# Softmax attention with the values as stationary weights and two heads side by side in one bank

## What was changed

The values become the stationary weights (128x64) and the turned probabilities stream (128 columns). The result is then turned: 64 values on partitions, 128 queries in columns. Two heads of a pair alternate, tile by tile; one writes partitions 0 to 63 of a bank and the other 64 to 127, in alternating matmuls, once both have their probabilities. When the four tiles of a pair are done, an engine copies the bank to SBUF (`oT`; ScalarE in mla and dsa, VectorE in nsa), TensorE turns it back with four transposes into another bank, and VectorE divides and writes both heads. `pT` has three slots in place of two. In nsa the first pair still multiplies each unit by itself. The calls that made low parts of the queries come one step earlier in dsa, since two heads now start together.

```diff
-    units = [(h, t) for h in range(len(heads)) for t in TILE_ORDER]
+    PAIR = 2 * TT
+    units = [(h + b, t) for h in range(0, len(heads), 2) for t in TILE_ORDER for b in range(2)]
+    new_head = [u % PAIR < 2 for u in range(len(units))]
     U = len(units)
+    single = 0 if guest is None else PAIR
+    slots = [u % 2 if u < single else (u - single) % 3 for u in range(U)]
+    before = [max([v for v in range(u) if slots[v] == slots[u]], default=None) for u in range(U)]
+    outs_at = [u + 1 if u < single else u - u % 2 + 2 for u in range(U)]
...
+            wT, oT = sb("pT", [P, 3, SEQ]), sb("oT", [P, SEQ])
+            pT = [wT[:, i, :] for i in range(3)]
         else:
             p, tmp = guest.p, guest.o
-        pT = sb("pT", [P, 2, SEQ])
+            wT, oT = sb("pT", [P, 2, SEQ]), guest.spare[:, 0, :]
+            pT = [wT[:, 0, :], wT[:, 1, :], guest.spare[:, 1, :]]
...
+            def last_of_pair(u):
+                return 0 <= u < U and u % PAIR == PAIR - 1
+
+            def keep_outs(engine, copy, u):
+                if u == PAIR - 1 and guest is not None:
+                    guest.wait_spare(engine)
+                if u >= PAIR:
+                    engine.wait_ge(outs_turned, u // PAIR)
+                engine.wait_ge(outs, u + 1)
+                copy(oT[:], c.ps[:, 6, :]).then_inc(outs_kept, 1)
...
+                    u = i - 6
+                    if last_of_pair(u):
+                        pe.wait_ge(outs_kept, u // PAIR + 1)
+                        if u >= PAIR:
+                            pe.wait_ge(kept, u // PAIR * 2)
+                        elif front is not None:
+                            front.wait_out(pe, 1)
+                        for j in range(TT):
+                            ins = nc.tensor.transpose(c.ps[:, 7, j * P:(j + 1) * P], oT[:, j * P:(j + 1) * P],
+                                                      c.ident)
+                        ins.then_inc(outs_turned, 1)
                     u = i - 4
-                    if 0 <= u < U:
-                        h, t = units[u]
+                    if 0 <= u < U and (u < single or u % 2):
+                        t = units[u][1]
                         pe.wait_ge(probsT, u + 1)
-                        if u % TT == 0 and h >= 2:
-                            pe.wait_ge(kept, h - 1)
-                        elif u % TT == 0 and front is not None:
-                            front.wait_out(pe, h)
+                        if u % PAIR < 2:
+                            if u >= PAIR:
+                                pe.wait_ge(outs_kept, u // PAIR)
+                            elif front is not None:
+                                front.wait_out(pe, 0)
+                        together = (u,) if u < single else (u - 1, u)
                         for j in range(t + 1):
-                            ins = nc.tensor.matmul(c.ps[:, 6 + h % 2, t * HD:(t + 1) * HD],
-                                                   pT[:, u % 2, j * P:(j + 1) * P], heads[h].values(j),
-                                                   start=(j == 0), stop=(j == t))
-                        ins.then_inc(outs, 1)
+                            for v in together:
+                                h = units[v][0]
+                                b = HD * (h % 2)
+                                ins = nc.tensor.matmul(c.ps[b:b + HD, 6, t * P:(t + 1) * P], heads[h].values(j),
+                                                       pT[slots[v]][:, j * P:(j + 1) * P],
+                                                       start=(j == 0), stop=(j == t))
+                        ins.then_inc(outs, len(together))
...
+                    if guest is not None and last_of_pair(i - 5):
+                        keep_outs(dve, nc.vector.tensor_copy, i - 5)
+                    if last_of_pair(i - 7):
+                        dve.wait_ge(outs_turned, (i - 7) // PAIR + 1)
+                        for b in range(2):
+                            h = units[i - 7][0] - 1 + b
+                            head, w = heads[h], weight[:, h % 2, :]
+                            wide = w.unsqueeze(2).broadcast_to([P, TT, HD])
+                            o = c.ps[:, 7, :].rearrange("p (t b d) -> p b t d", t=TT, b=2)[:, b]
+                            step(nc.vector.reciprocal(w, rsum[:, h % 4, :]))
+                            if head.gate is None:
...
+                        if before[u] is not None:
+                            act.wait_ge(outs, outs_at[before[u]])
+                        if guest is not None and u >= single and slots[u] == 2 and 2 not in slots[:u]:
+                            guest.wait_spare(act)
+                        nc.scalar.copy(pT[slots[u]][:, 0:nk], c.ps[:, 4 + u % 2, 0:nk]).then_inc(probsT, 1)
+                    if guest is None and last_of_pair(i - 5):
+                        keep_outs(act, nc.scalar.copy, i - 5)
...
+    def wait_spare(self, engine):
+        engine.wait_ge(self.scores, 1)
+        engine.wait_ge(self.q_his, NSA_H)
+        engine.wait_ge(self.q_los, NSA_H)
```

More of the change, by code:

```diff
@@ L2584, in __init__, with wait_score @@
         self.kept = kept
-    def wait_score(self, pe, i):
-        h, t = i // TT, i % TT
-        if t == 0 and h < MLA_H:
+    def wait_score(self, pe, i, h, new_head):
+        if new_head:
             self.kept(pe, 2 * h)
@@ L2641, in softmax_attention @@
             p, tmp = sb("p", [P, 3, SEQ]), sb("o", [P, 2, TT, HD])
+            wT, oT = sb("pT", [P, 3, SEQ]), sb("oT", [P, SEQ])
+            pT = [wT[:, i, :] for i in range(3)]
         else:
             p, tmp = guest.p, guest.o
-        pT = sb("pT", [P, 2, SEQ])
+            wT, oT = sb("pT", [P, 2, SEQ]), guest.spare[:, 0, :]
+            pT = [wT[:, 0, :], wT[:, 1, :], guest.spare[:, 1, :]]
         negmax, rsum, weight = sb("negmax", [P, 8]), sb("rsum", [P, 4, TT]), sb("weight", [P, 2, TT])
         NS = 4 if guest is None else 3
-        with c.stage(name, "scores", "maxed", "probs", "turned", "probsT", "outs", "kept", "step", "pool_step",
-                     "beside_done") as (
-                block, scores, maxed, probs, turned, probsT, outs, kept, step_sem, pool_step, beside_done):
+        with c.stage(name, "scores", "maxed", "probs", "turned", "probsT", "outs", "outs_kept", "outs_turned", "kept", "step",
+                     "pool_step", "beside_done") as (
+                block, scores, maxed, probs, turned, probsT, outs, outs_kept, outs_turned, kept, step_sem, pool_step,
+                beside_done):
+            def last_of_pair(u):
[7 more added lines that the diff above has]
+                copy(oT[:], c.ps[:, 6, :]).then_inc(outs_kept, 1)
             if meanwhile is not None:
@@ L2656, in _ @@
             def _(pe):
-                for i in range(U + 4):
+                for i in range(U + 6):
                     if i < U:
@@ L2663, in _ @@
                         if guest is not None:
-                            guest.wait_score(pe, i)
+                            guest.wait_score(pe, i, h, new_head[i])
                         if front is not None:
-                            front.wait_score(pe, i)
-                        if i % TT == 0 and ready is not None:
+                            front.wait_score(pe, i, h, new_head[i])
+                        if new_head[i] and ready is not None:
                             ready(pe, beside_done, h)
@@ L2709, in _ @@
                 step = Steps(dve, step_sem)
-                for i in range(U + 5):
+                if beside is not None:
+                    beside(dve, beside_done, -1)
+                for i in range(U + 7):
                     if i < U:
@@ L2723, in _ @@
                         guest.vector(dve, i)
[L2724 to L2737, removed]
+                    if guest is not None and last_of_pair(i - 5):
[9 more added lines that the diff above has]
+                            if head.gate is None:
+                                nc.vector.tensor_tensor(head.out, o, wide, ALU.mult).then_inc(kept, 1)
+                            else:
+                                step(nc.vector.tensor_tensor(w, w, head.gate, ALU.mult))
+                                step(nc.vector.tensor_tensor(tmp[:, h % 2], o, wide, ALU.mult))
+                                nc.vector.tensor_tensor(head.out, head.out, tmp[:, h % 2], ALU.add).then_inc(kept, 1)
             @block.scalar
             def _(act):
-                for i in range(U + 3):
+                for i in range(U + 6):
                     if i < U:
@@ L2747, in _ @@
                             act.wait_ge(turned, i - 2)
-                        if i % TT == 0 and h >= 4:
+                        if new_head[i] and h >= 4:
                             act.wait_ge(kept, h - 3)
@@ L2758, in _ @@
                         act.wait_ge(turned, u + 1)
-                        if u >= 2:
-                            act.wait_ge(outs, u - 1)
```

(22 more changed lines are left out.)

## What the kernel has to compute

```python
s = jnp.einsum('bqhd,bkhd->bhqk', qn, k_nope) + jnp.einsum('bqhd,bkd->bhqk', qr, k_rope)
...
p = jax.nn.softmax(jnp.where(causal, s, neg), axis=-1).astype(v.dtype)
return jnp.einsum('bhqk,bkhd->bqhd', p, v)
```

## The kernel as it stood

| | before |
|---|---|
| time of the profiled execution | 3142.83 us |
| its span in the profile | 3140.8 us |
| TensorE (PE) matmul busy | 3050.0 us, 97% |
| TensorE weight load (PEld) busy | 2580.1 us, 82% |
| VectorE (DVE) busy | 1806.4 us, 58% |
| ScalarE (ACT) busy | 1297.4 us, 41% |
| mean granted TensorE clock | 0.993 |

### Its profile

How to read it: one execution, slowest core, us unless ns; L and a number is a source line. 1 busy time by engine, 2 the same in 40 slices (tenths; PEclk the granted TensorE clock), 3 DMA queues, 4 the chain that set the end, 5 groups by cost and what they waited for, 6 DMA issues and landing times. The chain is left out here.

```text
span 3140.8 us, 46074 instructions
## 1 busy us (share of the span) xinstructions
PE 3050.0 (97%) x18130; PEld 2580.1 (82%) x18130; DVE 1806.4 (58%) x3244; ACT 1297.4 (41%) x2703; POOL 412.2 (13%) x410
## 2 busy tenths in 40 slices
PE   8999999999999999999999999999999999999997
PEld 6878888888878888888887788888888877888886
DVE  4886533435965434357567467474576675574654
ACT  4445432334454423244374343232643753332325
POOL 1031000001031000001215202010003044020010
PEclk9999999999999999999999999999999999999999
DMA  4111222222201222322100122223222000222221
GB/s 178 58 54 38 84 104 98 94 85 89 78 8 63 99 94 99 122 74 102 68 1 2 45 87 96 97 90 111 82 102 81 1 2 29 87 98 98 97 96 55
DMA packets 37284, 239.23 MB, mean 76 GB/s; under 512 B 4432, under 2 KB 5200, under 8 KB 15056
## 3 DMA queue, kind: packets, MB, share of 16 engines
q1 hardware_dynamic: 36080, 233.58, 20.9%
q10 hardware_dynamic: 992, 2.73, 0.3%
HBM read 234.19 MB, written 2.10 MB: 75 GB/s over the span
## 5 line engine op out<-in xcount | busy, mean ns | idle before, releaser
L278 PE MATMUL ps<-b_hl,bff_whl 128*128 128x512 f32 (+1 forms) x840 | 313.6, 373 | 0.0
L279 PE MATMUL ps<-b_hl,bff_whl 128*128 128x512 f32 (+1 forms) x840 | 313.2, 373 | 0.0
L280 PE MATMUL ps<-b_hl,bff_whl 128*128 128x512 f32 (+1 forms) x840 | 313.2, 373 | 0.0
L261 DVE SCALAR_TENSOR_TENSOR bff_whl<-ring,b_cols,bff_whl 128x512 fp32r<-128x512 f32 (+3 forms) x288 | 194.7, 738 | 186.3 <-ACT bff_whl L248 186.0
L248 ACT ACTIVATE bff_whl<-ring,b_cols 128x512 fp32r<-128x512 f32 (+3 forms) x288 | 173.5, 674 | 168.7 <-PE ps L280 168.7
L278 PE MATMUL ps<-a_hl,aff_whl 128*128 128x512 f32 (+1 forms) x648 | 238.9, 369 | 0.0
L279 PE MATMUL ps<-a_hl,aff_whl 128*128 128x512 f32 (+1 forms) x648 | 238.5, 368 | 0.0
L280 PE MATMUL ps<-a_hl,aff_whl 128*128 128x512 f32 (+1 forms) x648 | 238.5, 368 | 0.0
L258 DVE TENSOR_TENSOR aff_whl<-ring,aff_whl 128x512 fp32r<-128x512 f32 x160 | 99.8, 686 | 216.5 <-ACT aff_whl L246 216.5
L278 PE MATMUL ps<-aff_whl,a_hl 128*128 128x512 f32 (+5 forms) x544 | 204.9, 377 | 4.5 <-DVE a_hl L689 2.2
L279 PE MATMUL ps<-aff_whl,a_hl 128*128 128x512 f32 (+5 forms) x544 | 202.3, 372 | 0.0
(11 more groups left out here) (521 smaller groups left out, 7170.9 us busy)
## 6 DMA issues: line engine op xcount, KB each, us to landing
ring<-in_a_w_ff SPq DMA_DIRECT2D x64, 1024.0 KB, 4.6
ring<-in_b_w_up SPq DMA_DIRECT2D x32, 1024.0 KB, 4.8
ring<-in_a_w_in SPq DMA_DIRECT2D x16, 1024.0 KB, 4.6
ring<-in_b_w_down SPq DMA_DIRECT2D x16, 1024.0 KB, 4.6
ring<-in_b_w_in_att SPq DMA_DIRECT2D x12, 1024.0 KB, 4.7
ring<-in_b_w_up SPq DMA_DIRECT2D x16, 768.0 KB, 4.0
ring<-in_b_w_in_conv SPq DMA_DIRECT2D x12, 768.0 KB, 4.1
ring<-in_a_w_out SPq DMA_DIRECT2D x8, 1024.0 KB, 4.8
```

What stands on the lines that cost most here:

```text
L261: self.c.nc.vector.scalar_tensor_tensor(out=self.part(j, 1, k), in0=src[:, k, :], scalar=g[:, row + k:row + k + 1], in1=self.part(j, 0, k) ...
L278: nc.tensor.matmul(bank, sh, mh, start=start, stop=False)
L279: nc.tensor.matmul(bank, sh, ml, start=False, stop=False)
L280: return nc.tensor.matmul(bank, sl, mh, start=False, stop=stop)
```

## On the chip

Run time went up by 2.5%.

The changed kernel took 3223.66 us (median of 4 runs, 3218.16 to 3224.56) against 3143.22 us before: ratio 1.0251, 95% interval 1.0239 to 1.0263. It is 80 us slower. The profiled execution took 3218.16 us.

What follows compares the result with a forecast made beforehand. TensorE was taken to bound nsa, less clearly mla and dsa. Savings of 20 us (nsa) and 13 us (mla, dsa), less 9 us for later stage ends, gave -24 us, some 3118 us; predicted 3117 us, range 3097 to 3132.

Steps and rivals of the forecast that it cites:

- nearly all of it, 20 us: In the nsa stages: of the 22 us TensorE is relieved of there, 20 us would come off the time.
- about half of the relief, 13 us: In mla and dsa, relieved of 17 and 8 us: about half, 13 us, saved, as maximum, exponential and copies hold TensorE up.
- Room by busy time: In nsa: VectorE busy 36.37 and ScalarE 41.73 of 58 us, taken as room for nearly all the relief.
- 18 us for transposes: Turning the results back on TensorE: 96 added transposes at most 188 ns each, 18 us.
- 9 us for longer ends of the stages: Six stages each end 1.5 us later: bank copy, four transposes, writing two heads in place of one; 9 us.
- The relief of TensorE: Products with the values: 128.6 - 57 - 6 - 18, about 47 us less TensorE work over nsa, mla and dsa.
- 57 + 6 us: Cost of the new products: 57 us at 60 ns each, plus 6 us for nsa's first pair, which doesn't alternate.
- The rival: Products: alternating halves don't overlap, staying about 131 ns; transposes and ends add 18 + 9 us, 3169 us; slower overall 0.04.

## Afterwards

### Why the prediction was wrong

The forecast was 3117 us (3097 to 3132), faster at 0.91. The time was 3223.66, 2.5% slower.

**The main cause: the order of the units, which the forecast gave no price.** To let two heads' products alternate on halves of a bank, the change runs two heads tile by tile and finishes both at once. With that order alone, with the old products and with nothing turned back, the kernel took 3210.3 us against 3144.2: it lost 66 us, where the whole change lost 80 (part of both came by the clock, below). Two equal wide units now follow each other, and both heads are written out in one 2.4 us block on VectorE, ahead of a 512-wide unit's maximum; in one such place ScalarE waited 1.97 us for that maximum and TensorE 1.70 us for ScalarE. Writing the second head two steps later took the order-alone kernel to 3175.0 us; leaving the block and mixing the widths (the second head's tiles shifted by two, so that no two equal ones follow each other) took it to 3175.4; both took it to 3161.8. So 48 of the 66 us come from these two, which overlap: a long block in VectorE's queue, and a wide unit right behind it. In a steady pair of heads of nsa (the attention with twelve gated heads; mla and dsa are the other two) the longest gap between TensorE's matmuls was 1.52 us with the order alone, 0.31 and 0.77 with one remedy each, and under 0.1 with both. With both, nsa of the first layer took 73.41 us, against 94.06 with the order alone and 72.71 before.

**The step that failed** was "In nsa I expect nearly all of it, 20 us, since VectorE and ScalarE have room for it", with about half of the relief, 13 us, in mla and dsa. The waits that the new order makes stood in no term of the sum. Measured, the two nsa stages took 20.3 and 20.4 us longer, the mla stages 7.5 and 8.8, the dsa stages 5.4 each. Room by busy time (36 and 42 of 58 us) isn't room in the queue. In the timelines each engine works off its list in the program's order, and TensorE runs only a few units ahead: with three banks of scores in nsa, a score waits for the exponential three units back. Work of the same length in a worse place made it wait. The stages show it: in nsa TensorE's weight loads fell from 64.59 to 60.69 us while the stage grew from 72.71 to 92.97.

**The turning back was sized by its work and not by its wait.** The result of the new products lies turned; a copy to SBUF and four transposes for each pair of heads set it right. The forecast was 18 us for transposes and 9 us for longer ends of the stages. By difference it cost 29.2 us (3194.4 us with copy and transposes left out), which is near the sum by chance: TensorE stood 26.9 us before those transposes, waiting for a copy queued behind an exponential or a maximum. With the copy moved ahead of it the idle time was 7.0 us and the kernel took 3190.2 us.

**The relief of TensorE was oversized.** The forecast took the products from 128.6 to 57 + 6 us by busy time over count, 134 and 60 ns a record (a float32 matmul is two). From start to start the trace gives 111 ns before and 64 after: a group's busy time runs on to the end of its last matmul (one lasts 265 to 269 ns), while the next instruction has already started. For the four tile sizes a pair of heads took 2 x (0.89 + 0.67 + 0.45 + 0.22) = 4.46 us before and 1.02 + 0.81 + 0.59 + 0.37 = 2.79 after: 1.67 us, times 24 pairs, 40 us at most and not 66. On the order of the change the old products took 3210.3 us and the new ones, not turned back, 3194.4; but the second trace also has 38 us less at the half clock, up to 15 of the 15.9 us at the price below, so how much the cheaper products brought by themselves isn't shown. The Trainium skill, "Perfetto Trace Analysis", section "Identifying the Most-Contended Engine", calls matmul busy time a poor measure of how close TensorE is to its limit, and has the arithmetic done against the peak and the busy share of the weight loads read in its place; the trace agrees that it hides a relief: in mla matmul busy moved from 45.79 to 44.89 us and weight load busy from 36.55 to 29.38.

**The rival was the wrong one.** The danger named was that alternating halves don't overlap when different operands stream (3169 us). They do overlap: 16 records of a pair of 512-wide units took 1.02 us. In the first pair of nsa, where the same form doesn't alternate, 8 records took as long (1597.12 to 1598.14 us in the trace of the change, at the full clock), and 8 of the old form 0.89: the gain lies in the alternation, not in the form. The Trainium skill, "TensorEngine Tiling (Array Packing)", section "When to Use Tiling", names this swap of the stationary and the streaming side, with two column tiles, for 64 streaming columns; here it brought a record from 111 to 64 ns, and the section says nothing of the order that it needs.

**The clock made it dearer.** In nsa the granted clock fell from 0.98 and 0.95 to 0.89 and 0.84: for part of the time TensorE had the lower of its two levels, 1.2 in place of 2.4 GHz. Where the same eight units ran in two layers of one kernel, they took 10.61 us at the full clock and 15.92 at a mean of 0.59: 5.3 us for (1 - 0.59) x 2 x 15.92 = 13 us at the half level. The whole program's mean went from 0.993 to 0.983, some 65 us more at that level (49 to 114 in the traces); at this price it is at most 27 of the 80 us, an estimate, since TensorE waited in part of them anyway. With the order alone it was 158 us, so that up to 45 of those 66 us came by the clock; the 66 are thus no plain share of the 80. The same matmuls with both remedies had 83 us at the half level, which speaks for the waits as what drew the clock down. Executions of one kernel differ in it too: the order with both remedies took 3163.9 us at a mean clock of 0.987 and 3152.6 at 0.992; the change with the copy moved and the second head written later took 3172.5 at 0.988 and 3159.9 at 0.993, the clock of the kernel before.

**What stays open.** Of the price of the order, 18 us remain with both remedies, 9 in the execution at a clock of 0.992; why the first layer's dsa stage still takes 27.42 us against 24.24 isn't known. With the copy moved and the second head written later the change took 3169.9 us, still 26 us over the kernel before, 16 in the execution at 0.993. Its steady pairs are then near it (mla 10.79 against 11.02 us, nsa 10.11 against 9.77), so the remainder lies mostly in the start and the end of the stages and in the clock; how much each takes isn't shown.

### What to carry to other kernels

Before a change that makes an engine's work cheaper by reordering units, price the order by itself: run the new order with the old instructions, or follow one unit through every queue and see which long instruction now stands ahead of it. A copy that TensorE's next instructions wait for belongs ahead of the step's long work in the queue of the engine that makes it; here that move was worth 33.5 us and no instruction. Price a pipelined instruction from start to start, not by busy time over count. And set the granted clocks of two runs beside their times before a difference is put down to the work.

### What the runs showed of the hardware that was not expected

The granted clock in nsa of the kernel in which only the order of the units was changed, in stretches of 4 us (start and end, length, busy us and instructions of TensorE's matmuls and weight loads, VectorE, ScalarE and GpSimd, then the granted clock):

```profile
1589.00:1593.00 4.00, 1.61 (x11) 1.34 (x9) 1.81 (x4) 3.09 (x9) 0.00 (x0) 0.87 0.00 0
1593.00:1597.00 4.00, 4.00 (x19) 3.77 (x19) 0.89 (x2) 1.08 (x4) 0.00 (x0) 0.50 0.02 4
1597.00:1601.00 4.00, 4.00 (x21) 4.00 (x21) 0.29 (x1) 0.94 (x3) 0.00 (x0) 0.50 0.00 0
1601.00:1605.00 4.00, 4.00 (x22) 4.00 (x21) 0.85 (x2) 1.88 (x6) 0.00 (x0) 0.50 0.00 0
```

From 1589 to 1593 TensorE was busy for 1.61 of 4.00 us, and the mean clock was 0.87. Then came 12 us with TensorE busy throughout and the granted clock at 0.50, the 1.2 GHz level: the clock did not come back as soon as there was work. The Trainium skill, "TensorE: Matmul & The Clock Gate", section "HAM oscillation — how this bites in real kernels", tells of a clock that falls in waits (there for a DMA), so that the work behind them starts at the lower level; the fall behind this stretch of waiting agrees.
